# Spreading the second set of modulation vectors by a DRAM store and broadcast loads

### What does this kernel compute?

```python
def _layer(x, mod, h0, rows, p, want_state):
    shift1, scale1, gate1, shift2, scale2, gate2 = jnp.split(mod, N_MOD, axis=-1)
    hn = _rmsnorm(x, p['g_norm_mix']) * (1 + scale1) + shift1
    proj = jnp.einsum('bld,dk->blk', hn, p['w_in'])
    ...
    mix = jnp.einsum('blk,kd->bld', jnp.concatenate([y_pool, y_lru], axis=-1), p['w_out'])
    x = x + gate1 * mix
    hn2 = _rmsnorm(x, p['g_norm_ffn']) * (1 + scale2) + shift2
    x = x + gate2 * _ec_moe(hn2, p['w_router'], p['w_exp_gate'], p['w_exp_up'], p['w_exp_down'])
    ...
# mod = silu(c) @ w_mod + b_mod, once for the latents, once for the context
# _ec_moe: softmax router; each of 16 experts takes its top 128 latent and 16 context tokens;
# silu(x Wg) * (x Wu), Wd, scaled by the router's weight, added to the tokens. A final RMSNorm follows.
```

### What was edited?

The 16 pieces go. VectorE gathers the 64 columns (8 vectors of 8) in one tile, TensorE turns it once, VectorE copies the turned lines to SBUF, and they are stored to DRAM (64 lines of 128 numbers, 32 KB). Three loads then broadcast them to all partitions: gate1 (1 MB written in SBUF), scale and shift (2 MB), gate2 (1 MB). They are issued on the same queue as the loads of the residual's tiles, between the second and the third. The splits keep their order within each engine.

```diff
+    mod_lines = nc.dram_tensor("mod_lines", [8 * KC, P], f32).ap()
+    mod_line = mod_lines.rearrange("r n -> (r n)")
...
+        mod_cols = box[0][:, PH * GRID_W - 8 * KC:]
+        mod_turned = box[1][0:8 * KC, PH * GRID_W - P:]
...
@@ SyncE
-            for s in range(NT):
+            load_residual(0)
+            load_residual(1)
+            sp.wait_ge(lines_kept, 1)
+            sp.dma_start(mod_lines, mod_turned).then_inc(lines_stored, 16)
+            sp.wait_ge(lines_stored, 16)
+            sp.dma_start(bc[:, 0, :, :].rearrange("p s d -> p (s d)"), mod_line[0:2 * D].partition_broadcast(P))\
+              .then_inc(gate1_loaded, 16)
+            sp.dma_start(bc[:, 1:3, :, :].rearrange("p v s d -> p (v s d)"), mod_line[2 * D:6 * D].partition_broadcast(P))\
+              .then_inc(norm2_loaded, 16)
+            sp.dma_start(g2[:, :, :].rearrange("p s d -> p (s d)"), mod_line[6 * D:8 * D].partition_broadcast(P))\
+              .then_inc(gate2_loaded, 16)
+            for s in range(2, NT):
                 load_residual(s)
@@ ScalarE
-            for q in range(16):
-                v, s, h = q // 4, q // 2 % 2, q % 2
-                dst = bc[:, v, s, :] if v < 3 else g2[:, s, :]
-                act.wait_ge(rows_spread, q + 1)
-                act.activation(dst[:, 512 * h:512 * h + 512], ps[:, 6 + q % 2, :], ACT.Copy).then_inc(rows_kept, 1)
-                if q % 4 == 1 and q > 1:
-                    out_weight_high(q // 4)
-                if q == 7:
-                    act.wait_ge(gelu_used, LC)
-                    act.wait_ge(job_read, NJOBS)
-                    act.wait_ge(part_ready, NMOD2)
-                    mixer_high(0)
-
+            out_weight_high(1)
+            act.wait_ge(gelu_used, LC)
+            act.wait_ge(job_read, NJOBS)
+            act.wait_ge(part_ready, NMOD2)
+            mixer_high(0)
+            out_weight_high(2)
+            out_weight_high(3)
             mixer_high(1)
@@ VectorE
-            for q in range(16):
-                v, s, h = q // 4, q // 2 % 2, q % 2
-                src = (mod[:, GATE1:GATE1 + KC, s], scale_a[:, :, s], mod[:, SHIFT2:SHIFT2 + KC, s],
-                       mod[:, GATE2:GATE2 + KC, s])[v]
-                if q >= 2:
-                    dve.wait_ge(rows_spread, q - 1)
-                dve.tensor_tensor(box[q % 2][:, PH * GRID_W - 512:].rearrange("p (k n) -> p k n", k=4),
-                                  ident[:, :].unsqueeze(1).broadcast_to([P, 4, P]),
-                                  src[:, 4 * h:4 * h + 4].unsqueeze(2).broadcast_to([P, 4, P]), ALU.mult)\
-                   .then_inc(diag_ready, 1)
-                if q == 9:
-                    out_weight_low(1)
-                if q == 13:
-                    mixer_low(0)
+            for v, src in enumerate((mod[:, GATE1:GATE1 + KC, :], scale_a[:, :, :], mod[:, SHIFT2:SHIFT2 + KC, :],
+                                     mod[:, GATE2:GATE2 + KC, :])):
+                dve.tensor_copy(mod_cols[:, 16 * v:16 * v + 16].rearrange("p (s k) -> p s k", s=2),
+                                src.rearrange("p k s -> p s k")).then_inc(lines_ready, 1)
+            out_weight_low(1)
+            dve.wait_ge(lines_turned, 1)
+            dve.tensor_copy(mod_turned, ps[0:8 * KC, 7, 0:P]).then_inc(lines_kept, 1)
+            mixer_low(0)
             out_weight_low(2)
             out_weight_low(3)
             mixer_low(1)
-            dve.wait_ge(rows_kept, 16)
...
+                    if s == 0:
+                        dve.wait_ge(gate1_loaded, 16)
...
+                    if s == 0:
+                        dve.wait_ge(norm2_loaded, 16)
...
+                if isinstance(e, int) and e == 0:
+                    dve.wait_ge(gate2_loaded, 16)
@@ TensorE
-            pe.wait_ge(mod2_ready, 1)
             pe.wait_ge(state_kept, 1)
-            pe.wait_ge(ones_ready, 1)
-            for q in range(16):
-                pe.wait_ge(diag_ready, q + 1)
-                if q >= 2:
-                    pe.wait_ge(rows_kept, q - 1)
-                pe.matmul(ps[:, 6 + q % 2, :], ones[:, :], box[q % 2][:, PH * GRID_W - 512:], start=True, stop=True)\
-                  .then_inc(rows_spread, 1)
+            pe.wait_ge(lines_ready, 4)
+            pe.transpose(ps[0:8 * KC, 7, 0:P], mod_cols, ident[:, :]).then_inc(lines_turned, 1)
             pe.wait_ge(job_read, NJOBS)
             pe.wait_ge(gelu_used, LC)
-            pe.wait_ge(rows_kept, 16)
+            pe.wait_ge(lines_kept, 1)
```

More of the change, by code:

```diff
@@ L230, in hybrid_step_kernel @@
         vecs_turned, vecs_ready, silu_ready = sem("vecs_turned"), sem("vecs_ready"), sem("silu_ready")
-        mods_done, mod1_ready, mod2_ready = sem("mods_done"), sem("mod1_ready"), sem("mod2_ready")
+        mods_done, mod1_ready = sem("mods_done"), sem("mod1_ready")
         mod_rows_ready, mod1_turned, part_ready = sem("mod_rows_ready"), sem("mod1_turned"), sem("part_ready")
@@ L238, in hybrid_step_kernel @@
         box_ready, pooled = sem("box_ready"), sem("pooled")
-        diag_ready, rows_spread, rows_kept = sem("diag_ready"), sem("rows_spread"), sem("rows_kept")
+        lines_ready, lines_turned, lines_kept, lines_stored = (sem("lines_ready"), sem("lines_turned"), sem("lines_kept"),
+                                                               sem("lines_stored"))
+        gate1_loaded, norm2_loaded, gate2_loaded = sem("gate1_loaded"), sem("norm2_loaded"), sem("gate2_loaded")
         state_turned, state_kept, state_stored = sem("state_turned"), sem("state_kept"), sem("state_stored")
@@ L986, in _ @@
             link(one_plus_scale(SCALE2, "g_ffn"))
-            dve.nop().then_inc(mod2_ready, 1)
             dve.wait_ge(pooled, NG)
-            for q in range(16):
-                v, s, h = q // 4, q // 2 % 2, q % 2
-                src = (mod[:, GATE1:GATE1 + KC, s], scale_a[:, :, s], mod[:, SHIFT2:SHIFT2 + KC, s],
-                       mod[:, GATE2:GATE2 + KC, s])[v]
-                if q >= 2:
-                    dve.wait_ge(rows_spread, q - 1)
-                dve.tensor_tensor(box[q % 2][:, PH * GRID_W - 512:].rearrange("p (k n) -> p k n", k=4),
-                                  ident[:, :].unsqueeze(1).broadcast_to([P, 4, P]),
-                                  src[:, 4 * h:4 * h + 4].unsqueeze(2).broadcast_to([P, 4, P]), ALU.mult)\
-                   .then_inc(diag_ready, 1)
-                if q == 9:
-                    out_weight_low(1)
-                if q == 13:
-                    mixer_low(0)
+            for v, src in enumerate((mod[:, GATE1:GATE1 + KC, :], scale_a[:, :, :], mod[:, SHIFT2:SHIFT2 + KC, :],
[6 more added lines that the diff above has]
+            mixer_low(0)
             out_weight_low(2)
```

### What does the profiler show before the change?

The page is one execution under the profiler, slowest core; times in us unless marked ns, Lnnn a source line. Parts: engine busy times, 40 slices in busy tenths (PEclk is TensorE's granted clock), DMA queues, the critical chain, the costliest instruction groups (busy, mean ns, idle before and its releaser), DMA issues.

```text
span 1389.4 us, 21666 instructions
## 1 busy us (share of the span) xinstructions
PE 1243.3 (89%) x8292; PEld 1083.9 (78%) x8292; DVE 1107.3 (80%) x1469; ACT 636.9 (46%) x687; POOL 261.8 (19%) x229
## 2 busy tenths in 40 slices
PE   5899679899899920799999999999999999999993
PEld 1465445555588810799999999999999999999993
DVE  3468899897556898488888888888888888888886
ACT  4324335433533220455555555555555555555562
POOL 2215241200011102002201211210220221121144
PEclk9999899999999955799999999999999999999997
DMA  9832210223033262479988988988998898898885
GB/s 327 267 94 64 91 61 31 91 91 117 31 110 105 107 212 70 155 264 277 281 269 277 291 252 285 298 256 274 279 279 271 278 283 256 291 288 248 287 277 184
DMA packets 251382, 287.23 MB, mean 207 GB/s; under 512 B 5904, under 2 KB 239520, under 8 KB 251344
## 3 DMA queue, kind: packets, MB, share of 16 engines
q1 hardware_dynamic: 239224, 251.72, 55.5%
q0 software_dynamic: 10592, 30.19, 8.4%
q10 hardware_dynamic: 1528, 4.81, 0.9%
HBM read 263.10 MB, written 23.60 MB: 206 GB/s over the span
## 4 chain that ended last, share of the span: by engine, by line
PE 57%; DVE 1%; DMA 0%; POOL 0%; ACT 0%; issue 0%; POOLq 0%; ACTq 0%; DVEq 0%
PE ps L1469 40%; PE ps L1471 15%; PE ps L1427 1%; PE ps L1440 1%; PE ps L1429 1%; DMA x_c<-h_rows,gi_ctx 0%; DVE split L1123 0%; POOL out_dram L779 0%; PE ps L1446 0%; DVE o_c L1186 0%; DVE o_l L1194 0%; DVE xt L1166 0%; DVE x_l L1251 0%; ACT junk L628 0%; DVE raw L1224 0%
## 5 line engine op out<-in xcount | busy, mean ns | idle before, releaser
L1469 PE MATMUL ps<-xt,split 128*128 128x288 f32 x2048 | 510.9, 344 | 2.8 <-DVE xt L1166 2.8
L1471 PE MATMUL ps<-xt,split 128*128 128x144 f32 x2048 | 472.5, 231 | 0.0
L1123 DVE TENSOR_TENSOR split<-raw,split 128x2048 fp32r<-128x2048 f32 x192 | 438.1, 2283 | 0.0
L566 ACT ACTIVATE split<-raw 128x2048 fp32r<-128x2048 f32 x192 | 367.1, 1913 | 148.3 <-PE ps L1471 148.3
L1471 PEld LDWEIGHTS ps<-xt,split 128*128 128x128 f32 x2048 | 395.5, 193 | 0.0
L1469 PEld LDWEIGHTS ps<-xt,split 128*128 128x128 f32 x2048 | 388.4, 190 | 2.8 <-issue 2.8
L1469 PE MATMUL ps<-hid,split 128*128 128x288 f32 x1024 | 255.0, 344 | 1.2 <-DVE hid L1128 1.2
L1471 PE MATMUL ps<-hid,split 128*128 128x144 f32 x1024 | 235.7, 230 | 0.0
L1321 PE MATMUL ps<-h_t,raw 128*128 128x384 f32 x576 | 195.4, 501 | 24.3 <-ACT r_a L491 22.1
L1471 PEld LDWEIGHTS ps<-hid,split 128*128 128x128 f32 x1024 | 196.9, 192 | 0.0
L1469 PEld LDWEIGHTS ps<-hid,split 128*128 128x128 f32 x1024 | 193.3, 189 | 1.9 <-issue 0.9
(11 more groups left out here) (262 smaller groups left out, 1351.9 us busy)
## 6 DMA issues: line engine op xcount, KB each, us to landing
raw<-in_w_exp_gate_dram SPq DMA_DIRECT2D x64, 1024.0 KB, 5.1
raw<-in_w_exp_up_dram SPq DMA_DIRECT2D x64, 1024.0 KB, 5.1
raw<-in_w_exp_down_dram SPq DMA_DIRECT2D x64, 1024.0 KB, 5.7
raw<-in_w_mod_dram SPq DMA_DIRECT2D x24, 1024.0 KB, 11.8
raw<-in_w_in_dram SPq DMA_DIRECT2D x6, 1024.0 KB, 7.3
y_rows<-x POOLq DMA_DIRECT2D x9, 512.0 KB, 5.1
h_rows<-hn POOLq DMA_DIRECT2D x9, 512.0 KB, 2.9
raw<-y_rows SPq DMA_DIRECT2D x9, 512.0 KB, 5.6
```

What stands on the lines that cost most here:

```text
L566: act.activation(split[:, j % SPLIT, 0, :, :], raw[:, slot(MOE0 + j), :, :], ACT.Copy).then_inc(hi_done, 1)
L1123: dve.tensor_tensor(split[:, j % SPLIT, 1, :, :], raw[:, slot(MOE0 + j), :, :], split[:, j % SPLIT, 0, :, :].bitcast(f32), ALU.subtract).t ...
L1469: pe.matmul(out[:, 0:2 * CAP], split[:, j % SPLIT, 0, c, i * P:(i + 1) * P], src[:, c, :, :].rearrange("p h n -> p (h n)"), start=(c == 0) ...
L1471: ins = pe.matmul(out[:, 0:CAP], split[:, j % SPLIT, 1, c, i * P:(i + 1) * P], src[:, c, 0, :], start=False, stop=(c == KC - 1))
```

### How long did it take before?

| what | before |
|---|---|
| time, median of 3 runs | 1395.61 us (1395.61 to 1396.57) |
| profiled execution, its span | 1389.4 us |
| busy: TensorE, VectorE, ScalarE, GpSimd | 89%, 80%, 46%, 19% of the span |
| the 16 pieces on TensorE (L1350) | first starts at 344.58 us, last run of them at 358.44 us |
| a piece on VectorE (L995), on ScalarE (L520) | 0.69 us, 0.60 us |
| high part of a unit of W_out on ScalarE (L431) | 1.90 us |
| last ScalarE work before the pieces | ends at 343.6 us |
| the product of tile 0 is first read (L1058) | 375.56 us |
| TensorE between the last tile and the experts (486 to 553 us) | busy for 9.24 us |

### What happened to the run time?

New time over old: 0.9901, so faster.

| what | before | after |
|---|---|---|
| time, median (4 runs each) | 1395.61 us (1395.41 to 1396.57) | 1378.80 us (1377.52 to 1382.71) |
| ratio, 95% interval | | 0.9901 (0.9881 to 0.9921) |
| profiled execution, its span | 1389.4 us | 1380.9 us |
| the instruction that makes scale_a starts (the vectors are ready 0.2 us later) | 343.42 us | 347.84 us |
| output product starts, behind scale_a's start | 20.59 us | 5.87 us |

The two medians lie 16.8 us apart, the two profiled spans 8.5 us. (The ratio is the recorded estimate and not the quotient of these medians, 0.988; of 1395.61 us it makes 13.8 us.) The traces show what pulls the spans together: the vectors are ready 4.4 us later in the traced execution of the new kernel, although nothing ahead of them was changed.

The account below looks back on a forecast made before the run. No single engine was taken to bound the stretch, but a chain across engines up to the output product. Starting that product 14.5 us earlier, less 0.3 us for possible losses, gave 1381.4 us, range 1378 to 1390.

Parts of the forecast that it names:

- The product starts 14.5 us earlier: Tile 0's output product, after the second modulation vectors: predicted to start at about 349.5 us instead of 364.0 us.
- the chain of splits: From 343.7 us to the product: W_out high part 1.9, low part 2.28, turned-lines copy 0.3, first-tile low part 1.22 us.
- Sixteen rounds over three engines stand between: Between scale_a (343.6 us) and the output product (364.0 us): VectorE diagonal, TensorE product, ScalarE copy, with splits woven in.
- An earlier start reaches the end undiminished: From the output product on, tiles and VectorE routing follow its start up to the experts, so all 14.5 us should remain.
- The clock may fall in the idle 4.5 us, I take 0.3 us off: TensorE's idle time ahead of the output product: a little loss from a falling clock or load waits, 0.3 us allowed.
- The loads keep up, with 2 us to spare: Broadcast loads after the store: gate by 357 us, needed at 361; scale and shift by 365, needed at 366.9; no wait.
- The rival, 128 reads of the same lines: Broadcast loads at the final gain's pace: 3 MB land about 398 us, 31 us late; kernel 1412 us; slower outcome given 0.05.

### Why the prediction came near, and where it did not

The time fell from 1395.61 to 1378.80 us (a second session: 1395.57 to 1382.17), where 1381.4 us was predicted, within a range of 1378 to 1390. In what follows "ready" is the start of the instruction that completes the second modulation vectors, and the way is the time from there to the first reading of the output product of tile 0.

- **The main cause: TensorE no longer does the 16 pieces ahead of tile 0's output product.** They are 32 float32 instructions of 512 columns, 13.6 us of TensorE. With the pieces kept but put inside the product, so that it starts as early as in the changed kernel and no piece makes TensorE wait, the kernel took 1394.73 us against 1395.57, and the way was 33.0 us, against 32.1 before and 19.4 after the change. So an early start with the pieces still to do brings nothing; the work taken from TensorE does.
- **"The product starts 14.5 us earlier": right in size.** It was worked out along the chain of splits (1.9 + 2.28 + 0.3 + 1.22 us) as 349.5 instead of 364.0 us. Counted from the ready vectors the start moved from 20.59 to 5.87 us, 14.7 us.
- **"Sixteen rounds over three engines stand between": right as an order, not as a cost.** The rounds of VectorE, TensorE and ScalarE were told as a chain of waits. From the first piece to the last, 344.58 to about 362.4 us, TensorE had 13.6 us of work in 17.8 us. The forecast of the time did not need this. What was expected of later runs did: it took 0.47 us for such a product, read from x16 in 7.69 us, where the profile counts instructions and each float32 product is two. Measured were 0.85 us, 33 products in 28.0 us.
- **"An earlier start reaches the end undiminished": right.** From the first reading to the end it is 1013.84 us before and 1013.63 us after. With unused products ahead of the output product that made the way 21.3 us longer than in the changed kernel, the time rose by 21.3 us, from 1382.17 to 1403.50 us.
- **"The clock may fall in the idle 4.5 us, I take 0.3 us off": mis-sized; it cost 2.0 us.** The 0.3 us were to cover this and any wait for the loads. TensorE was idle for 4.83 us, its granted clock was 0.76 over 350 to 364 us (1.00 before) and 0.50 from 353.7 to 358.1 us, and the product's first ten instructions ran at that lower level of 1.2 GHz, 0.43 us apart in place of 0.23. With five products whose result nothing uses in the gap the clock stayed at 1.00, at 2.4 GHz, and the output product took 11.53 us in place of 13.6 to 13.7, with the broadcast loads under it. The Trainium skill, "TensorE: Matmul & The Clock Gate", section "What's actually happening", says that the clock is throttled by default and that activity releases it; this trace agrees.
- **"The loads keep up, with 2 us to spare": right that nothing waits, mis-sized by 7.3 us.** The spare time is 9.3 us. The store landed in 1.8 us, not 4, and the first 3 MB 9.6 us after the first issue, where 13 us were allowed; the slower clock put their use off by another 2.0 us. The rival, 128 reads of the same lines at 7.7 us for 512 KB, did not occur: 4 MB took 12.2 us. That the 7.7 us of the final gain's load were queueing fits its place, issued at 1332.3 us right behind four loads of 1 MB of expert weights, but was not measured by itself.
- **The sum.** 14.7 us of start less 2.0 us of clock is 12.7 us. Told by TensorE's time, the way of 32.1 us before was 13.6 us of pieces, 11.55 us of product and so 7.0 us of waiting; after the change it is 13.56 us of product and 5.9 us ahead of it. By the medians, 13.4 us were measured in the second session; the forecast had taken 14.2 us off. The 16.8 us of the first session come with a first stage whose length varies: in seven traces, of the kernels before and after and of variants that leave the first stage alone, the vectors are ready at 343.4 to 343.8 us or at 347.5 to 348.0 us. That the first session's runs fell on its two sides unevenly fits this (the changed kernel's four were 1377.52, 1377.55, 1380.04 and 1382.71 us), but the traces cover only one execution each, so it was not shown. From 1395.61 us the traced 12.7 us lead to 1382.9 us, so the mechanism as measured lands 1.5 us above the forecast; that the first session's median came out 2.6 us below it was luck and no part of the argument.

### What carries over to other kernels?

When a product with ones spreads vectors over partitions in float32, price it by the time between successive results on TensorE (0.85 us for 512 columns here) and not by rows whose count may be instructions, and ask whether a small DRAM store and broadcast loads (here 6.4 us from the store's issue to the first table, 11.4 us to the third megabyte) are done before the first use. If so the TensorE time saved on a serial stretch comes back, here 13.6 us of work for 13 us of time. Then look at the gap that is left on TensorE, 4.83 us here. Five products whose result nothing uses shortened the way from the ready vectors to the product's first reading by 2.2 us, from 19.4 to 17.2 us; ten overran the gap and made it 21.0 us. That five shorten the kernel's time was not shown: it was 1379.49 us, within the changed kernel's 1377.52 to 1382.85 us.

### What did the runs show of the hardware that was not expected?

Broadcast loads of the same DRAM lines to 128 partitions were no slower than loads of distinct data. DMA rates from 345 to 370 us in the kernel after, in 40 slices (GB/s):

```profile
GB/s 344 342 357 226 0 0 85 275 393 406 414 112 13 50 2 0 210 210 446 433 446 433 446 472 446 472 446 419 288 419 433 419 275 26 0 0 0 0 0 0
```

The last rise is the broadcasts, most slices at 419 to 472 GB/s and one at 288. The first, up to 357, is the last of W_out, and the second, up to 414, the residual's tiles.

The unchanged first stage comes in two lengths, with the granted clock at different levels at the same place. From 320 to 332 us, first in the changed kernel with five unused products in TensorE's gap at 344 us (vectors ready at 343.69 us), then in a second trace of the changed kernel itself (347.96 us):

```profile
320.00:332.00 12.00, 12.00 (x39) 7.07 (x38) 7.78 (x19) 0.00 (x0) 0.00 (x0) 1.00 0.00 0
```

```profile
320.00:332.00 12.00, 12.00 (x31) 6.73 (x31) 10.37 (x25) 0.00 (x0) 0.00 (x0) 0.82 0.01 1
```

The clock in this stretch was 1.00 in the three traces with early vectors and 0.82 to 0.86 in the four with late ones. What sets it apart was not tried.

And the end can take back what the middle gained. From the first reading of tile 0's product to the end it was 1017.2 us with the five unused products, against 1013.5 us. With them ScalarE waited 12.8 us in total for the loads of the accumulated rows in the last expert, and in the changed kernel's second trace 8.9 us. Waits, 1300 us to the end, with the five products:

```profile
ACT junk L622 <- DMA raw<-y_rows: 12.8, 4, 4.5
```

changed kernel, second trace:

```profile
ACT junk L622 <- DMA raw<-y_rows: 8.9, 4, 3.2
```

Why these loads came later there was not tried.
